# Moving one VectorE operation ahead of the row maximum, and six matmul groups of the output projection into the last attention steps

### Which function is being tuned?

```python
D_MODEL, SEQ = 1024, 512
B_HEADS, B_NOPE, B_ROPE, B_VDIM, Q_BLOCK = 16, 64, 32, 64, 128

def mla(u, w_in, q_norm, w_qb, kv_norm, w_kvb, w_out):
    ...
    def block_fn(args):
        qn_b, qr_b = args
        logits = (jnp.einsum('bqhd,bshd->bhqs', qn_b, k_nope)
                  + jnp.einsum('bqhr,bsr->bhqs', qr_b, k_rope)).astype(jnp.float32) * scale
        probs = jax.nn.softmax(logits, axis=-1)
        return jnp.einsum('bhqs,bshd->bqhd', probs.astype(v.dtype), v)

    o = lax.map(block_fn, (qn, qr)).swapaxes(0, 1).reshape(B_, S, B_WIDTH)
    return (o * jax.nn.silu(z)) @ w_out
```

### Which lines change?

VectorE's list for step (h, t) had the row maximum, then the lo part of the turned probabilities, then the gate of head h - 2 (in t = 1). In odd h the gate now stands first. On TensorE the first output tile of the layer's `b_out` projection was eight blocks, all behind the last attention step. Six of them now stand in the three steps after the last scores, two at the head of each; each waits for its own pair of heads (`o_ready`), and the last two stay behind the attention. For the windowed layer (`"a"`) only the form of the wait changes: one block at a time in place of all eight.

```diff
+            def out_block(l, src, o_ready, k):
+
+                pe.wait_ge(o_ready, k + 1)
+                if k == 0:
+                    free_bank(LT[l + "_out"])
+                w = weights(CH[l + "_out"])
+                m = mm3(ps[:, LT[l + "_out"] % LIN, :], cols(w, P * k), (src[0][:, k, :], src[1][:, k, :]), k == 0, k == KT - 1, skip=True)
+                if k == KT - 1:
+                    m.then_inc(lin_done, 1)
+
-            def rest(l, src, after, o_ready):
+            def rest(l, src, after, o_ready, begun):
 
                 pe.wait_ge(pt_ready, n2 if l == "a" else n2 + 16 * NT)
-                pe.wait_ge(o_ready, 8)
-                tiles(l + "_out", KT, src)
+                for k in range(begun, KT):
+                    out_block(l, src, o_ready, k)
+                tiles(l + "_out", KT - 1, src, first=1)
...
-            rest("a", B, A, R["o2"])
+            rest("a", B, A, R["o2"], 0)
...
             def mla_piece(h, t):
+                if h == B_HEADS and t >= 1:
+                    for k in (2 * t - 2, 2 * t - 1):
+                        out_block("b", A, R["o3"], k)
...
-            rest("b", A, B, R["o3"])
+            rest("b", A, B, R["o3"], 2 * (NT - 1))
...
                 for i in range(attn3.steps + 2 * NT):
                     h, t = divmod(i, NT)
                     first(h, t)
+                    if t == 1 and h % 2 == 1 and 2 <= h < B_HEADS + 2:
+                        half_out(h - 2)
                     if h < B_HEADS:
                         maxima3(i)
                     if 0 <= i - 3 < attn3.steps:
                         turn_lo3(i - 3)
-                    if t == 1 and 2 <= h < B_HEADS + 2:
+                    if t == 1 and h % 2 == 0 and 2 <= h < B_HEADS + 2:
                         half_out(h - 2)
                     after(h, t)
```

### What does the profiler show before the change?

How to read it: one execution, slowest core, us unless ns; L and a number is a source line. 1 busy time by engine, 2 the same in 40 slices (tenths; PEclk the granted TensorE clock), 3 DMA queues, 4 the chain that set the end, 5 groups by cost and what they waited for, 6 DMA issues and landing times.

```text
span 1591.5 us, 19697 instructions
## 1 busy us (share of the span) xinstructions
PE 1461.7 (92%) x6850; PEld 1152.2 (72%) x6850; DVE 969.9 (61%) x1513; ACT 726.6 (46%) x1249; POOL 227.5 (14%) x218
## 2 busy tenths in 40 slices
PE   5898899979969999999998999988989989999896
PEld 3687676767837888887884887777767768777775
DVE  5669777558665655554225448884552568788454
ACT  4424554553344545453214227773442446566342
POOL 3104633231100000000000000101110012222111
PEclk9999899989989999999999999999999999999998
DMA  9532234236512232233221322112222220000321
GB/s 386 202 105 80 79 126 136 82 105 214 185 37 79 85 100 95 89 100 99 92 92 55 106 84 61 57 37 106 83 77 79 78 68 14 27 28 27 106 81 65
DMA packets 39881, 151.65 MB, mean 95 GB/s; under 512 B 4784, under 2 KB 4928, under 8 KB 39040
## 3 DMA queue, kind: packets, MB, share of 16 engines
q1 hardware_dynamic: 29664, 105.92, 20.2%
q0 software_dynamic: 10144, 44.76, 7.8%
HBM read 144.37 MB, written 6.29 MB: 95 GB/s over the span
## 4 chain that ended last, share of the span: by engine, by line
PE 69%; DVE 18%; ACT 7%; issue 5%; DMA 1%; DVEq 0%; POOL 0%; ACTq 0%; SPq 0%; POOLq 0%
PE ps L629 21%; PE ps L630 20%; PE ps L631 20%; DVE w_lo L1508 3%; PE ps L751 2%; ACT w_hi L1051 2%; PE ps L686 1%; DVE c_acc L1590 1%; PE ps L721 1%; DMA w_raw<-in_w 1%; DVE ps L1590 1%; DVE minus_s L1617 1%; PE ps L706 1%; DVE p L1639 1%; DVE tmp L1740 1%
## 5 line engine op out<-in xcount | busy, mean ns | idle before, releaser
L629 PE MATMUL ps<-a_hi,w_hi 128*128 128x512 f32 x880 | 361.6, 411 | 20.7 <-ACTq L1332 11.8
L631 PE MATMUL ps<-a_hi,w_lo 128*128 128x512 f32 x880 | 350.6, 398 | 0.0
L630 PE MATMUL ps<-a_lo,w_hi 128*128 128x512 f32 x880 | 350.4, 398 | 0.0
L1508 DVE TENSOR_TENSOR w_lo<-w_raw,w_hi 128x1024 fp32r<-128x1024 f32 x130 | 169.2, 1304 | 157.9 <-ACT w_hi L1051 157.3
L629 PEld LDWEIGHTS ps<-a_hi,w_hi 128*128 128x128 f32 x880 | 167.2, 190 | 65.0 <-ACTq L1332 12.7
L631 PEld LDWEIGHTS ps<-a_hi,w_lo 128*128 128x128 f32 x880 | 166.9, 190 | 40.7
L630 PEld LDWEIGHTS ps<-a_lo,w_hi 128*128 128x128 f32 x880 | 167.4, 190 | 35.8 <-issue 0.5
L1051 ACT ACTIVATE w_hi<-w_raw 128x1024 fp32r<-128x1024 f32 x138 | 144.5, 1048 | 74.2 <-PE ps L631 57.0
L629 PE MATMUL ps<-b_hi,w_hi 128*128 128x512 f32 x240 | 99.0, 413 | 10.4 <-DVE b_lo L1919 5.5
L630 PE MATMUL ps<-b_lo,w_hi 128*128 128x512 f32 x240 | 96.5, 402 | 0.0
L631 PE MATMUL ps<-b_hi,w_lo 128*128 128x512 f32 x240 | 96.4, 402 | 0.0
(11 more groups left out here) (314 smaller groups left out, 2994.0 us busy)
## 6 DMA issues: line engine op xcount, KB each, us to landing
w_raw<-in_w SPq DMA_DIRECT2D x198, 512.0 KB, 3.5
ada_a<-in_ada POOLq DMA_DIRECT2D x16, 512.0 KB, 7.9
ada_g<-in_ada POOLq DMA_DIRECT2D x16, 512.0 KB, 3.8
ada_b<-in_ada POOLq DMA_DIRECT2D x16, 512.0 KB, 4.2
x_resid<-in_x POOLq DMA_DIRECT2D x2, 2048.0 KB, 11.9
pl_store<-pl_out POOLq DMA_DIRECT2D x2, 2048.0 KB, 8.7
pl<-pl_store POOLq DMA_DIRECT2D x2, 2048.0 KB, 9.0
alibi<-in_alibi POOLq DMA_DIRECT2D x16, 192.0 KB, 2.9
```

Of the source, the lines that this page charges most:

```text
L629: pe.matmul(o, w[0], r[0], start=start, stop=False, skip_group_check=skip)
L630: pe.matmul(o, w[0], r[1], start=False, stop=False, skip_group_check=skip)
L631: return pe.matmul(o, w[1], r[0], start=False, stop=stop, skip_group_check=skip)
L1508: dve.tensor_tensor(w_lo[:, n % SLOTS, :], w_raw[:, n % RAW, :], w_hi[:, n % SLOTS, :].bitcast(F32), ALU.subtract).then_inc(w_lo_done, 1)
```

### How long did it take before?

| | |
|---|---|
| median time | 1593.29 us |
| profiled execution, its time and its span | 1593.33 us, 1591.5 us |
| busy over the span | TensorE 92%, VectorE 61%, ScalarE 46%, GpSimd 14% |
| chain that ended last, by engine | TensorE 69%, VectorE 18%, ScalarE 7% |
| 1345 to 1388 us (steady full attention) | TensorE 39.95, VectorE 34.30, ScalarE 26.88 of 43.00 us |
| 1431 to 1472 us (steady full attention) | TensorE 37.84, VectorE 33.15, ScalarE 26.77 of 41.00 us |
| 1472 to 1485 us (last steps, start of the projection) | TensorE 7.88, VectorE 6.21, ScalarE 6.20 of 13.00 us |
| 1485 to 1500 us (output projection) | TensorE 15.00 of 15.00 us, granted clock 0.90 |

### What was predicted before the run?

The prediction took TensorE, about 93% busy in steady full attention, to set the pace. Gains of 8 us (gate) and 2.5 us (early blocks) summed to 10.5 us, so 1582.8 us, range 1579 to 1589.

### What happened to the run time?

New time over old: 0.9894, so faster.

The changed kernel took 1575.64 us (median of 4 runs, 1573.93 to 1580.18) against 1593.13 us before (4 runs, 1592.9 to 1593.7): 0.9894 of the time, 95% interval 0.9873 to 0.9915, 17.5 us less by the medians. The profiled execution took 1576.45 us with a span of 1574.7 us. The forecast of 10.5 us was too small.

The account below looks back on a forecast made before the run.

Parts of the forecast that it names:

- The later maximum: Full attention, odd steps: the row maximum comes 0.69 us later; TensorE shouldn't see it, as its exponential is wanted two steps on.
- The slower outcome that the forecast put at some 1599 us: Full attention: 9.1 us stay as lo-part waits, 0.7 us more in each of six; last head 2.3 us later; slower 0.05.
- the clock's term: Full layer's output projection: the slow clock after the wait before it should stay about as it is; no gain counted.
- 4.2 + 0.7 us: Full layer's projection behind the wait: six blocks of three matmuls moved ahead, 4.2 us; block six filling part of it, 0.7 us.

### Why was the forecast too small?

By stretches of the two traces, the whole change gained 16.7 us: 7.5 by the gate ahead of the row maximum, the largest part, 4.7 in the windowed layer, 3.5 by the early blocks of the full layer's projection (6.5 - 2.0 - 1.0), and 1.0 between the windowed projection and the full attention. The forecast had 8, nothing, 2.5 and nothing.

**Main cause of the miss: the windowed layer, to which the forecast gave nothing.** The change replaced the wait for all eight blocks by one for each block in both layers, so it does not touch the full attention alone: it reaches the windowed layer too, where no block was moved. The forecast took this for a change of form and had no term for it; that is the step that failed. TensorE had stood there 3.06 us until the last pair of heads was written; with the wait for one block at a time it does the first blocks meanwhile and finds the last ready. From the last gate to the first residual addition it takes 5.3 us in place of 10.0. With the wait for all eight put back into the changed kernel, it takes 10.9 us (in a trace whose clock was low before that wait already; 10.0 in the other traces with it), and the kernel 1582.15 in place of 1575.64 us; with the wait for each block as the only change to the kernel before, 5.2 us. These 4.7 us are most of the 17.5 - 10.5 = 7.0 us that the forecast missed.

The 4.7 us are 3.1 us of wait and 1.6 us of clock. Before, the tile's 24 matmuls took 7.2 us (1084.32 to 1091.53), after, 5.65 us (1080.91 to 1086.56): before, some of them came 0.43 us apart, at the lower clock, after an idle TensorE; with the wait gone all come 0.23 us apart. The granted clock over 12 us from the last gate on was 0.86 before and 1.00 after. The Trainium skill, "TensorE: Matmul & The Clock Gate", section "Wait — 56ns, not 53.3ns?", gives 426.7 ns from matmul to matmul for 512 columns at 1.2 GHz and 215.7 at 2.4 GHz; the traces agree with the first (0.43 us) and are a little longer than the second (0.23 us).

**The gate ahead of the row maximum: right.** The forecast was that the six waits of TensorE for the gate (9.1 us) would go and about 1 us return elsewhere: 8 us. With the reorder alone the stretch of the row maxima shrank from 170.3 to 163.1 us, 7.2 us, and by 7.5 us in the whole change. In both traces the granted clock over this stretch was 0.98, and in the kernel before 0.99; where it was 0.99 with the reorder too (the whole change with the windowed layer's whole wait put back), the stretch took 161.7 us, 8.6 us less. The later maximum cost TensorE nothing that the waits show: the one for the exponential stayed at 3.7 us. The slower outcome that the forecast put at some 1599 us adds up to 1599.8 us by its own terms; it did not come.

**The early blocks: the mechanism was right, the clock's term was off.** The forecast said that the blocks put off the last head by 2.3 us and leave 4.2 + 0.7 us less behind it, 2.6 us gained. The last `a_lo` came 2.0 us later behind the last maximum (10.1 to 12.1), and what is behind it got 6.5 us shorter (48.0 to 41.5), 1.6 us more than the 4.9 of seven blocks (the six moved ones, and the seventh, which fills part of the wait). The part that failed is "the slow clock after the wait should stay about as it is": in the 20 us behind the last `a_lo` the granted clock was 0.91 before and 1.00 after, and with the blocks alone it was 1.00 too. In the kernel with the windowed wait put back it fell to 0.91 behind the same wait of 2.5 us, and there the stretch was 43.1 us, 4.9 us less than before: just the forecast's term. So this 1.6 us is a gain that two of these three traces have and one has not. At the very end 1.0 us goes back: the last two matmuls, which sum squares, took 2.07 us in place of 1.12, at a lower granted clock (0.61 in place of 0.94 in the 4 us around them). They took 1.76 to 2.07 us in all three kernels with the early blocks and 1.12 us in the three without; why is not shown.

**What stays open.** Between the windowed projection and the full attention the changed kernel was 1.0 us shorter, with a full clock in one stretch (1.00 from 1247 to 1267 us, before 0.91 from 1252 to 1272) and 1.6 us more wait for a weight's lo part. Right behind it, in the first 20 us of the row maxima, its clock was lower (0.83, before 0.91). The other four kernels differ there by -0.2 to +0.4 us; one profile each doesn't say whether the change did it. Of the 7.0 us that were missed, the stretches account for 6.2 (4.7 in the windowed layer, 1.0 here, 1.0 more by the early blocks, 0.5 less by the gate); the rest is the difference between the medians (17.5 us) and the two profiled executions. Nor do the timed medians of the three parts (2.4, 5.1 and 3.0 us) sum to 17.5 us; their intervals are 4.6 to 5.6 us wide, and the stretches sum to 4.8 + 7.2 + 3.8 = 15.8 us.

### What carries over to other kernels?

Price each line of a diff that changes a wait, also one that seems only to be written differently: a wait for all parts of a sum in front of its first part leaves the engine idle until the last part is there, and a wait for each part in turn fills that time with the parts that are ready. When an engine in strict order makes another wait, look for a finished piece of work that stands behind one not yet needed; swapping the two can be worth most of the wait if the delayed one has slack, here 7.2 to 8.6 of 9.1 us. An idle TensorE costs more than the wait where the matmuls behind it run at half the clock: here 3.1 us of wait cost 4.7. Before two traces are compared, see whether the granted clock fell in the same places in both; here a fall more or less in a stretch moved it by 1 to 1.6 us.

### What did the runs show of the hardware?

Ahead of the windowed projection TensorE waited 3.06 us in four kernels: the one before, the ones with the gate order alone and with the full layer's early blocks alone, and the whole change with that wait put back. In the 12 us from the last gate of that layer on, the granted clock was 0.86 in the first three and 0.67 in the fourth; in the two kernels without the wait it was 1.00. The fourth took 0.9 us more to the first residual addition (10.9 and 10.0 us), but its clock had been at the lower level before the wait (0.50 from 1080 to 1085 us).

Before the last block of the full layer's first projection tile TensorE waited 2.5 us in three kernels: the whole change, the same with the windowed wait put back, and the early blocks alone. In the first and the third the granted clock stayed at 1.00 in the 20 us from the last `a_lo` on; in the second it was 0.91, where matmuls of 512 columns came 0.43 us apart for a time in place of 0.23. The cost was 1.6 us (43.1 to 41.5 us). And before the last two matmuls of the kernel TensorE waited 2.7 us in all six traces; the two took 1.12 us in three of them and 1.76 to 2.07 us in the others. A wait of the same length was thus followed by a full clock in one trace and by a low one in another.

The Trainium skill, "PSUM — Partial Sum Buffer", section "Engine vs sequencer instructions", says that matmuls start and complete in program order. The traces agree: in the kernel before, nothing of the windowed projection ran while its wait stood ahead of it, though seven of its eight blocks needed only pairs of heads that had been written long before (the lo part ahead of the last one was begun at 1075.91 us, and the projection at 1084.32).
